# Four raw jobs open the MLP, embedding and latent-attention stages behind the post norm

**Profiler page.** One profiled execution on the slowest core, in us unless ns is written; L12 is line 12 of the kernel. 1 busy time (PEld: TensorE's weight loads), 2 busy tenths in 40 slices (PEclk: granted clock), 3 DMA queues, 4 the chain that ended last, 5 costly groups with the idle time before them and its releaser, 6 DMA issues.

```text
span 2953.9 us, 42196 instructions
## 1 busy us (share of the span) xinstructions
PE 2778.8 (94%) x13840; PEld 2158.9 (73%) x13840; DVE 1351.7 (46%) x2440; ACT 1221.1 (41%) x1879; POOL 1070.2 (36%) x809
## 2 busy tenths in 40 slices
PE   8999999899998999999989999998799999999997
PEld 6887777667666777778876888875467766888875
DVE  6345333876666676777635111225553445212132
ACT  4224433544443554545434222344353553333232
POOL 5444332433231522433343444432212212544433
PEclk9999999999999999999999999999899999999998
DMA  4322221211111311222222333321101101323322
GB/s 161 92 93 81 72 69 56 79 58 36 50 43 34 93 58 58 85 65 67 68 86 68 96 99 99 93 86 54 43 29 50 50 29 57 106 93 99 92 71 71
DMA packets 59958, 213.41 MB, mean 72 GB/s; under 512 B 6624, under 2 KB 7008, under 8 KB 59872
## 3 DMA queue, kind: packets, MB, share of 16 engines
q1 hardware_dynamic: 58064, 208.46, 22.8%
q10 hardware_dynamic: 1520, 2.75, 0.3%
q0 software_dynamic: 288, 1.05, 0.1%
HBM read 210.14 MB, written 2.10 MB: 72 GB/s over the span
## 4 chain that ended last, share of the span: by engine, by line
PE 39%; issue 37%; POOL 15%; DVE 7%; ACT 1%; DMA 0%; POOLq 0%; DVEq 0%; SPq 0%; ACTq 0%; PEldq 0%
POOL weights_low L371 15%; PE bank L1246 11%; PE bank L1248 11%; PE bank L1247 11%; DVE work L1682 2%; PE bank L1349 1%; PE bank L1027 1%; PE bank L1047 1%; DVE mixed L2257 1%; DVE work L1679 0%; DVE residual L2261 0%; DVE activations_low L451 0%; PE bank L496 0%; DVE work L931 0%; DVE work L929 0%
## 5 line engine op out<-in xcount | busy, mean ns | idle before, releaser
L371 POOL TENSOR_TENSOR weights_low<-weights_raw,weights_high 128x512 fp32r<-128x512 f32 x782 | 1041.4, 1353 | 1730.9 <-ACT weights_high L355 1711.4
L1246 PE MATMUL bank<-activations_high,weights_high 128*128 128x512 f32 x2912 | 1186.7, 408 | 37.4 <-POOL weights_low L371 13.1
L1248 PE MATMUL bank<-activations_high,weights_low 128*128 128x512 f32 x2912 | 1143.7, 393 | 0.0
L1247 PE MATMUL bank<-activations_low,weights_high 128*128 128x512 f32 x2912 | 1142.5, 392 | 0.0
L1246 PEld LDWEIGHTS bank<-activations_high,weights_high 128*128 128x128 f32 x2912 | 552.0, 190 | 179.1 <-DVE activations_low L451 22.7
L1248 PEld LDWEIGHTS bank<-activations_high,weights_low 128*128 128x128 f32 x2912 | 550.9, 189 | 117.9
L1247 PEld LDWEIGHTS bank<-activations_low,weights_high 128*128 128x128 f32 x2912 | 552.7, 190 | 109.1 <-issue 7.7
L355 ACT ACTIVATE weights_high<-weights_raw 128x1024 fp32r<-128x1024 f32 x387 | 407.3, 1054 | 351.9 <-PE bank L1248 337.3
L2706 DVE TENSOR_TENSOR mixed<-bank,mixed 128x512 f32 x64 | 44.3, 692 | 285.0 <-PE bank L1248 285.0
L2691 DVE SCALAR_TENSOR_TENSOR to_split<-bank,work 128x512 f32<-128x512 f32 x64 | 44.3, 692 | 202.3 <-ACT work L2668 202.3
L2668 ACT ACTIVATE work<-bank 128x512 f32<-128x512 f32 x64 | 38.2, 596 | 150.2 <-PE bank L1248 150.2
(11 more groups left out here) (430 smaller groups left out, 3169.1 us busy)
## 6 DMA issues: line engine op xcount, KB each, us to landing
weights_raw<-weights SPq DMA_DIRECT2D x391, 512.0 KB, 3.6
out_t<-residual SPq DMA_DIRECT2D x1, 2048.0 KB, 7.0
residual<-x_t ACTq DMA_DIRECT2D x2, 512.0 KB, 7.8
residual<-x_t POOLq DMA_DIRECT2D x2, 512.0 KB, 10.3
work<-p_t ACTq DMA_DIRECT2D x2, 512.0 KB, 3.7
const<-consts SPq DMA_DIRECT2D x1, 713.0 KB, 12.7
root<-positions ACTq DMA_DIRECT2D x2, 256.0 KB, 3.0
const<-consts SPq DMA_DIRECT2D x1, 321.0 KB, 11.7
```

Source lines behind the costliest of these rows:

```text
L371: K.nc.gpsimd.tensor_tensor(K.w_lo[:, s, part], K.raw[:, s, part], K.w_hi[:, s, part].bitcast(F32), ALU.subtract).then_inc(K.job_sems["low ...
L1246: K.nc.tensor.matmul(dst, wh, K.act_hi[:, t, :], start=k == 0, stop=False)
L1247: K.nc.tensor.matmul(dst, wh, K.act_lo[:, t, :], start=False, stop=False)
L1248: ins = K.nc.tensor.matmul(dst, wl, K.act_hi[:, t, :], start=False, stop=k == len(tiles) - 1)
```

**Timings so far.**

| what | us |
|---|---|
| median of three | 2955.11 |
| profiled execution | 2955.71, span 2953.9 |
| TensorE matmul busy | 2778.8 (94%) |
| VectorE busy | 1351.7 (46%) |
| ScalarE busy | 1221.1 (41%) |
| GpSimd busy | 1070.2 (36%) |
| TensorE busy in 1480 to 1490, the last HGRN2 head | 3.98 of 10 |
| rope projections, first to last boundary | 2086.95 to 2124.58 |
| last matmul of the last projection job starts | 2921.2 |
| one VectorE pass over a tile of 128 x 512 in the post norm | 0.747 and 0.685 |

**Reference program.**

```python
for i in range(2):
    a = rms_norm(h, pre_mix_norm[i])
    m = hgrn2_mixer(a, ...) if i == 0 else mla_mixer(a, ...)
    h = h + rms_norm(m, post_mix_norm[i])
    f = square(relu(rms_norm(h, pre_mlp_norm[i]) @ w1[i])) @ w2[i]     # 1024 -> 4096 -> 1024
    h = h + rms_norm(f, post_mlp_norm[i])
    e = p[i] @ w_ple_proj[i]                                           # 256 -> 1024
    h = h + rms_norm(sigmoid(h @ w_ple_gate[i]) * e, ple_norm[i])
# in mla_mixer: proj = a @ w_in; cq, ckv, k_rope = split(proj, 384, 256, 64)
#               cq = rms_norm(cq); ckv = rms_norm(ckv); rope on q and k; 16 heads
```

**Modification.** The MLP, embedding and latent stages take raw tiles: while the post norm of the stage before updates `X` tile by tile, ScalarE and VectorE split each tile times the weight column of the norm (or the bare tile for the gates), without the norm's own factor. Four jobs advance together over these tiles. The sum of squares of the pre norm is taken along the way on VectorE, and its factor is applied at the bank: in the MLP inside relu, in the latent stage through the norms of the query and key. The embedding's projections run ahead of its gates, the rope angles move into the embedding stage, and rope rotations trail one job behind. The last HGRN2 head takes four gate jobs instead of two, the final norm of the first block moves to the end of that stage's output, and the output is stored tile by tile.

```diff
+def raw_quad(e, c, split, stage=None, tiles=A_TILES):
+    jobs = [job_parts(e, c + r, None, tiles) for r in range(4)]
+    for k in range(DT - 1):
+        split_wait(e, split, k + 1)
+        for parts in jobs:
+            next(parts)
+    split_wait(e, split, DT)
+    for r, parts in enumerate(jobs):
+        next(parts)
+        if stage and r == 1:
+            stat_sum(e, stage)
...
+def post_act(e, step, split, tile0=0, col=None, squares=None):
...
+    for k in range(DT):
+        e.eng.wait_ge(K.sem("x_ready"), X_DONE[step] - DT + k + 1)
+        K.nc.scalar.activation(K.act_hi[:, tile0 + k, :], K.X[:, k, :], ACT.Copy, scale=col(k) if col else 1.0) \
+            .then_inc(K.sem("split_high_done"), 1)
+        if squares:
+            square_of(e, squares, k, K.X[:, k, :])
+        yield
...
 def post_dve(...):
+    for k in range(DT):
+        e.steps.step(v.scalar_tensor_tensor(K.M[:, k, :], K.M[:, k, :], K.col(weight, col0 + k), K.rstd[:, :],
+                                            ALU.mult, ALU.mult))
+        if split and k:
+            low(k - 1)
+        e.steps.wait()
+        v.tensor_tensor(K.X[:, k, :], K.X[:, k, :], K.M[:, k, :], ALU.add).then_inc(K.sem("x_ready"), 1)
+        if squares and k:
+            sum_square(e, squares, k - 1)
...
 def mlp_pe(e, name):
-    prenorm_pe(e, name, c0)
+    raw_quad(e, c0, name + "_h", name)
...
-    for r in range(2, DT):
+    for r in range(4, DT):
         job(e, c0 + r)
...
 def mlp_act(e, name, layer):
+    root_scalar(e, name, False)
+    def first(q, n, r, trip, weight=True):
+        if weight:
+            weight_high(e, c0 + r + AHEAD, trip)
+        e.eng.wait_ge(K.sem("relu_done"), q * DT + n + relus + 1)
+        e.eng.wait_ge(K.sem("split_done"), q * DT + n + y0)
+        K.nc.scalar.activation(K.y[:, 0, :], relu, ACT.Square).then_inc(K.sem("y_done"), 1)
...
+    for n in range(DT):
+        first(0, n, n % SLOTS, n // SLOTS, n > 0)
...
 def mlp_dve(e, name, layer):
+        v.scalar_tensor_tensor(relu, bank_of(e, c0 + r)[:, :], 0.0, K.rstd[:, :], ALU.max, ALU.mult) \
+            .then_inc(K.sem("relu_done"), 1)
...
 def ple_pe(e, name):
+    for k in range(2):
+        job_start(e, c0 + k)
+        for t in range(4):
+            use = PLE_USES[4 * k + t]
+            ring.claim(use, nth)
+            ring.written(product(e, c0 + k, ring.bank(use)[:, :], A_TILES[:2], 2 * t))
+            if (k, t) == (0, 1):
+                stat_sum(e, f"mlp{layer}_post")
...
+    raw_quad(e, gate, name + "_h", None, B_TILES)
+    for r in range(4, DT):
+        job(e, gate + r, None, B_TILES)
...
 def ple_act(e, name, layer):
+    weight_high(e, gate + 1)
+    projected(0)
+    root_scalar(e, f"mlp{layer}_post", False)
+    projected(1)
+    h = post_act(e, f"mlp{layer}", name + "_h", DT)
     for k in range(DT):
+        if k < DT - 2:
+            projected(k + 2)
+        take(h, 1)
+        if k in (3, 6):
+            weight_high(e, gate + 2 + k // 6)
...
 def mla_pe(e):
+    raw_quad(e, c0, "mla_h", "mla")
+    job(e, c0 + 4)
+    stat_sum(e, "mla_q")
+    job(e, c0 + 5)
+    split_wait(e, "mla_cq", 3)
...
+    for k in range(1, 4):
+        first(k)
+        done(k - 1)
+        second_of(k)
+        turn(k - 1)
...
 def hg_pe(e):
-    head(H8 - 1, 2)
+    head(H8 - 1, 4)
...
-            sync.dma_start(out.rearrange("(t p) s -> p t s", p=P), K.X[:, :, :]).then_inc(sem("stored"), 16)
+            for k in range(DT):
+                sync.wait_ge(sem("x_ready"), X_DONE[stages[-1]] - DT + k + 1)
+                sync.dma_start(out[k * P:(k + 1) * P, :], K.X[:, k, :]).then_inc(sem("stored"), 16)
```

More of the change, by code:

```diff
@@ L516, in root_scalar, with square_of, sum_square, norm_split_vector @@
         e.eng.wait_ge(K.sem("square_used"), FIRST_SQUARE[stage] + n)
-    bias = K.c("eps_squared") if stage == "hg" else K.c("eps")
-    inverse_root(e, K.rstd[:, :], K.root[:, :], K.ps[STAT_BANK][:, :], bias).then_inc(K.sem("rstd_ready"), 1)
+    bias = K.c("eps_squared") if stage in ("hg", "mla_q", "mla_kv") else K.c("eps")
+    out, tmp = K.rstd[:, :], K.root[:, :]
+    if stage in MLA_SUMS:
+        out, tmp = K.M[:, MLA_SUMS[stage], :], K.M[:, 5, :]
+    if stage == "mla":
+        tmp = K.M[:, 5, :]
+    inverse_root(e, out, tmp, K.ps[STAT_BANK][:, :], bias).then_inc(K.sem("rstd_ready"), 1)
+MLA_SUMS = {"mla_q": 6, "mla_kv": 7}
+def square_of(e, stage, k, src):
+    K, t = e.K, FIRST_SQUARE[stage] + k
+    e.eng.wait_ge(K.sem("square_used"), t - 1)
+    K.nc.scalar.activation(K.sq[:, t % 2, :], src, ACT.Square, scale=STAT_SIZE[stage][1] ** -0.5) \
+        .then_inc(K.sem("square_ready"), 1)
+def sum_square(e, stage, k):
+    K, t, v = e.K, FIRST_SQUARE[stage] + k, e.K.nc.vector
+    e.eng.wait_ge(K.sem("square_ready"), t + 1)
+    e.eng.wait_ge(K.sem("square_used"), t)
+    sq, total = K.sq[:, t % 2, :], K.M[:, MLA_SUMS[stage], :] if stage in MLA_SUMS else K.root[:, :]
+    if k:
+        ins = v.tensor_tensor(total, total, sq, ALU.add)
+    elif stage in MLA_SUMS:
+        ins = v.scalar_tensor_tensor(total, K.root[:, :], EPS, sq, ALU.mult, ALU.add)
+    else:
+        ins = v.tensor_copy(total, sq)
+    ins.then_inc(K.sem("square_used"), 1)
 def stat_vector(e, stage):
     e.eng.wait_ge(e.K.sem("rstd_ready"), STAT_NO[stage] + 1)
-def norm_split_vector(e, stage, split, source, weight, col0, n, tile0=0, free_after=None):
+def norm_split_vector(e, split, source, weight, col0, n, tile0, factor):
     K = e.K
-    if free_after is not None:
-        e.eng.wait_ge(K.job_sems["done"], free_after)
     for k in range(n + 1):
@@ L595, in stat_sum @@
     e.eng.wait_ge(K.sem("square_used"), FIRST_SQUARE[stage] + n)
-    K.nc.tensor.matmul(K.ps[STAT_BANK][:, :], K.c("ones")[:, 0:P], K.root[:, :], start=True, stop=True) \
+    total = K.M[:, MLA_SUMS[stage], :] if stage in MLA_SUMS else K.root[:, :]
+    K.nc.tensor.matmul(K.ps[STAT_BANK][:, :], K.c("ones")[:, 0:P], total, start=True, stop=True) \
         .then_inc(K.sem("sum_ready"), 1)
+def raw_quad(e, c, split, stage=None, tiles=A_TILES):
[9 more added lines that the diff above has]
+            stat_sum(e, stage)
 def renorm_vector(e, stage, c, fix_at=4):
@@ L2365, in hg_pe @@
         head(i, 4)
-    head(H8 - 1, 2)
+    head(H8 - 1, 4)
     c0 = FIRST_JOB["hg_gate"]
-    for r in range(4, DT):
+    for r in range(6, DT):
         job(e, c0 + r)
     out_pe(e, "hg_out", "hg_y")
-    post_pe(e, "hg")
+    stat_tensor(e, "hg_post")
 def hg_act(e):
@@ L2430, in head @@
             logs(i)
+        else:
+            e.eng.wait_ge(K.sem("hg_decayed"), 2 * H8)
+            gate_silu(0)
+            y_pair_scalar(e, "hg_y", 0)
+            weight_high(e, c0 + 6 + AHEAD, i)
+            gate_silu(1)
+            weight_high(e, c0 + 7 + AHEAD, i)
         for d in range(2):
@@ L2438, in head @@
             to_ends(i)
+        else:
+            y_pair_scalar(e, "hg_y", 1)
+            nc.scalar.preload_act_table_set("natural_log_exp_and_others")
         e.eng.wait_ge(K.sem("hg_o"), i + 1)
@@ L2558, in head @@
         ring.read("vt", v.tensor_copy(b.v_tok, by_block(ring.bank("vt")[:, :])))
+        if not more:
+            gated(0)
         ring.wait("at1", i)
@@ L2581, in head @@
             sums(i)
+        else:
+            gated(1)
         for d in range(2):
@@ L2610, in hg_dve, with mlp_col @@
     head(H8 - 1, False)
[L2611 to L2618, removed]
+    for t in range(2, DT):
+        gated(t)
     out_m_dve(e, "hg_out", "hg")
-    post_dve(e, "hg", "post_mix_norm_2", 0)
+    post_dve(e, "hg", "post_mix_norm_2", 0, "mlp0_h", 0, mlp_col(K, 0), "mlp0")
 HG_STEPS = 36
 TRIP = DT // SLOTS
+def mlp_col(K, layer):
+    return lambda k: K.col("pre_mlp_norm_2", layer * DT + k)
 def mlp_pe(e, name):
     c0 = FIRST_JOB[name]
-    prenorm_pe(e, name, c0)
+    raw_quad(e, c0, name + "_h", name)
     def second(q):
@@ L2650, in mlp_pe, with mlp_act, quarter @@
         second(n + 1)
-    post_pe(e, name)
 def mlp_buffers(K):
     return K.work[:, 0:S]
[L2658 to L2661, removed]
+def mlp_act(e, name, layer):
+    K, relu, c0, y0 = e.K, mlp_buffers(e.K), FIRST_JOB[name], FIRST_SPLIT[name + "_y"]
+    relus = 4 * DT * (XSTEPS[:XSTEPS.index(name)].count("mlp0"))
+    root_scalar(e, name, False)
[5 more added lines that the diff above has]
+        K.nc.scalar.activation(K.y[:, 0, :], relu, ACT.Square).then_inc(K.sem("y_done"), 1)
+        e.eng.wait_ge(K.sem("y_done"), q * DT + n + y0 + 1)
+        K.nc.scalar.activation(at(K.act_hi, n + DT), K.y[:, 0, :], ACT.Copy).then_inc(K.sem("split_high_done"), 1)
+    def quarter(q):
@@ L2670, in mlp_act @@
-                K.nc.scalar.activation(at(K.act_hi, n + DT), K.y[:, 0, :], ACT.Copy).then_inc(K.sem("split_high_done"), 1)
+                first(q, i * SLOTS + r, r, q * 2 * TRIP + i)
+    for n in range(DT):
+        first(0, n, n % SLOTS, n // SLOTS, n > 0)
+    with e.eng.Fori(0, 3) as k:
         with e.eng.Fori(0, TRIP) as i:
             for r in range(SLOTS):
```

(166 more changed lines are left out.)

345 lines of the change are left out of this document (154 added, 191 removed).

**Forecast.** TensorE was taken to bound the kernel, with gains at stage boundaries where it has no job: 11 + 14 + 18 + 18 + 6 + 8 + 9 = 84 us, so 2955 - 84 = 2871 us, range 2842 to 2900.

**Outcome.** New time over old: 0.9754, so faster.

| | us |
|---|---|
| before, median | 2955.25 |
| after, median of four | 2882.4 (2880.93 to 2883.41) |
| ratio after to before | 0.9754, 95% interval 0.9742 to 0.9766 |
| span of the profiled execution | 2953.9 before, 2879.9 after |

The kernel is 72.9 us faster; the two spans differ by 74.0 us. Both kernels run the same number of matmuls in their jobs, stage by stage, so the place of the last one of each stage shows where the 74.0 us came from. "Lead" is the start of that matmul before less its start after, and "forecast" is the term of the prediction for that stretch.

What follows compares the result with a forecast made beforehand.

Steps and rivals of the forecast that it cites:

- Five to six microseconds for each MLP: Mixer-to-MLP0 boundary and its like at MLP1: matmuls fed by the post norm itself; net 5.5 us, twice, 11 us gained.
- 11 won by the four opening jobs: MLP opening: VectorE owes each tile some 3.0 us against 2.7 us of matmuls, so four jobs end about 11 us earlier.
- 5.5 lost to the fifth job's late weights: MLP: four weight slots held until the end, fifth job's weights converted after root and first activation; about 5.5 us stall.
- Seven for each embedding stage: MLP to embedding: projections fill 10.9 of some 17 us lost, fourth gate's weights wait for tile 6; 7 us gained, twice.
- Eighteen from the embedding's last job to the latent stage: Last projection to first latent matmul: 31.9 us before, about 14 us remaining, 18 us gained.
- the 14 us for the chain behind the last gate: Embedding's end to first latent matmul: about 14 us said to remain of 31.9 us.
- Query norm 18: Latent stage: the query norm shrinks from 24 to 6 us, 18 us gained.
- last mixer head 8: Last mixer head, idle for 6.0 of 10 us, gains 8 us from two more jobs.
- tail 9: Kernel's end: each tile stored as it is done instead of one store at 2946.48, gates ending the stage; 9 us gained.
- rope projections 6: Latent stage: the rope projections gain 6 us.
- Nothing at HGRN2's start: Start of the HGRN2 stage, up to its last head: the prediction had no gain there, 0 us.
- The way in which it could end slower: Late quad weights and longer ScalarE and VectorE chains repeat in eight MLP quarters at 12 us: 96 us, 2967 us; slower 0.02.

**Why the prediction was right in the sum and wrong in its terms.**

**The main cause.** The change took TensorE's idle time out of the stage boundaries: the last matmul of the second embedding stage comes 61.7 us earlier and the span ends 74.0 us earlier, while the long middle of the latent stage gained nothing (its matmuls come 55.68 us earlier at its start and 55.71 at its end). Most of the gain depends on jobs that run while the post norm is still producing tiles. With the same kernel held at each opening until all eight tiles were split, the time was 2934.7 us against 2882.4: 52.3 of the 72.9 us were gone, some 5 of them by more matmuls at the lower clock. The largest single step was the query norm, 24.0 us between jobs before and 3.4 after. Before, in that gap, came the rope sines (2063.96 to 2066.40 on ScalarE, one table load among them), then query squares, sum, root and split, and then the same for the keys, before TensorE could start the rope projections. After, the query statistic and root are taken during the fifth and sixth job, and the key norm under the first rope projection.

**The time.** 2871 us with a range of 2842 to 2900 was forecast, 2882.4 came: inside the range, 11 us above the likeliest time. But the sum of 84 us hides terms that were off in both directions, and that it came so near is in part luck: the steps that it priced brought 65.0 us, and 9.0 came from a move that it did not price.

- *Five to six microseconds for each MLP: 11 won by the four opening jobs, 5.5 lost to the fifth job's late weights.* 3.2 us came. The opening won what was forecast: its 96th and last matmul started at 1572.47, where before it had started at 1599.86, 27.4 us earlier in a stage that began 16.5 us earlier, so 10.9 us were won where 11 was said. Two misses cancelled in this: the first matmul came 10.2 us behind the mixer's last where 8.7 was said, and then VectorE needed 2.53 us for a tile and not the 3.0 of the forecast, so that TensorE's 2.7 us set the pace. The stall of the fifth job was 5.0 us where 5.5 was said. What the sum left out is the price after the stall: the next 13 steps from matmul to matmul took 5.7 us (1577.47 to 1583.19) instead of 2.9, a further 2.8 us. With the fifth job's weights converted before the root the kernel took 2871.1 us: 11.3 us back, most of them in the two MLPs (5.3 and 5.2).
- *Seven for each embedding stage, as the fourth gate's weights are converted only behind tile 6 of the post norm.* 2.7 and 2.8 came. The cause was seen, with the third gate's weights behind tile 3 beside it; its size was not. The jobs go round tile by tile, so one job without weights stops all four: TensorE started 9 of the opening's 96 matmuls from 1919.1 on and the tenth only at 1930.4, 24.0 us after the MLP's last, again at half pace at first (0.43 us from matmul to matmul), and the fifth gate then waited 1.2 us for a bank. With those weights converted behind tiles 1 and 2 the kernel took 2862.6 us and both stages were 10.5 us shorter.
- *Eighteen from the embedding's last job to the latent stage.* 9.8 came: of 32 us, about 14 were to remain, and 22.5 did, 19.5 from the last gate to the first latent matmul and 3.0 by which the six jobs then took longer than before (35.8 instead of 32.7 us; the sums for the latent stage's norm and the query norm now lie among them, with a wait of 0.9 us for a root). The step that failed is the 14 us for the chain behind the last gate, which leave no time for engines that are late there. All four opening gates end together, near 1950, so VectorE gets its first product at 1953.6 and its 15 passes for the rope angles crowd into the rest of the stage; ScalarE waits for the products, up to 5.0 us, and comes to the sines of the angles only at 1975.6. So both are behind at the last gate, and the sum of the post norm waits 7.2 us, while in the second embedding stage, which has neither angles nor sines, that wait is 1.3 us. Moving ScalarE's sines away changed nothing (2882.6 us), as VectorE's passes there then took 1.75 us under GpSimd's weight conversions instead of 0.69. Opening with two jobs cut the 19.5 us to 11.7. That the angles are what makes VectorE late is read from the two stages; no run moves them alone.
- *Query norm 18, last mixer head 8, tail 9, rope projections 6.* 20.7, 7.6, 12.3 and 2.7 came. Some 5 us of the tail are the store: the span ends 2.5 us behind VectorE's last pass, where it had ended 7.4 us after the issue of the single store. In the rope projections TensorE's waits did fall by 6 us, from 12.0 to 6.0; why only 2.7 us came of it stays open.
- *Nothing at HGRN2's start.* 9.0 us came there, about 1 of them already ahead of the first head and within the scatter of the runs. The move of the first block's final norm was in the diff and was put at nothing without a reason. Before, eight VectorE passes (8.2 us) stood in front of the copy that the first head needs. With the norm put back there the kernel took 2889.9 us, 7.5 us more.
- *The way in which it could end slower*, late weights in every MLP quarter, did not come: the 26.8 us that TensorE waits for low weights in the MLP and embedding stages lie in six waits, one behind each MLP's opening (4.6 each) and two in each embedding's (1.8 and 7.0).

**What four jobs at a time were worth.** The raw tiles paid; four jobs on them, with the weights queued as they were, did not. With two jobs on the raw tiles and the other two behind them, nothing else altered, the kernel took 2850.6 us, 31.8 us less than with four. Four jobs hold all four weight slots until the last tile, so the next weights can only be converted after it, and they finish together, so everything behind them comes in a burst. Two jobs leave TensorE up to 0.9 us idle at a tile, but two slots are free for conversion meanwhile. How much of the 31.8 us belongs to each of the single waits is not shown: the MLP's wait and the gates' wait gave 11.3 and 19.8 us when each was removed alone, with four jobs kept. If these two added up, four jobs would take about 2851.3 us, level with two; no run has both, so it is not shown that four jobs are worse once their weights come early. Why query norm, rope and first heads are also 4.6 us shorter with two jobs stays open; no run isolates it.

**What to carry to other kernels.**

Start a stage's matmuls on tiles that the stage before is still producing, and let the norm's factor follow at the bank or in a later norm: holding the jobs back until the last tile cost 52 us here. See that the weights of the jobs behind the opening are converted in time: either open fewer jobs than there are weight slots (31.8 us here), or put the conversion in its engine's queue ahead of the root and the activations (11.3 and 19.8 us here). And price what the diff moves at a quiet place too: a block of passes taken out of a queue just ahead of a critical copy gave 7.5 us, more than the two MLP openings together (3.2 each).

**What the runs showed of the hardware.**

A wait of TensorE can cost more than its length. In the change, 5.0 us from the start of one matmul to that of the next, before the fifth MLP job, were followed by 12 steps of 0.427 us; with 1.5 us in the same place the steps stayed at 0.227. The windows of the change (length, PE busy, PEld, DVE, ACT, POOL, granted clock, DMA share, GB/s) show the granted clock:

```profile
1572.00:1578.00 6.00, 1.39 (x5) 0.88 (x4) 1.98 (x3) 4.39 (x8) 1.85 (x2) 0.87 0.00 0
1578.00:1584.00 6.00, 6.00 (x17) 4.66 (x16) 3.15 (x4) 4.27 (x7) 5.14 (x5) 0.56 0.48 130
1584.00:1590.00 6.00, 6.00 (x28) 4.97 (x27) 2.40 (x3) 3.23 (x5) 4.24 (x4) 1.00 0.59 180
```

and those of the kernel with the fifth job's weights early:

```profile
1571.00:1577.00 6.00, 4.86 (x22) 3.68 (x21) 1.99 (x3) 3.44 (x6) 2.15 (x2) 1.00 0.31 87
1577.00:1583.00 6.00, 5.43 (x24) 4.21 (x23) 3.04 (x4) 4.39 (x7) 4.31 (x4) 1.00 0.15 41
```

A mean of 0.56 over 6 us with 17 matmuls is mostly the lower of the clock's two levels, 1.2 of 2.4 GHz, and 1.00 the upper. The Trainium skill, page "TensorE: Matmul & The Clock Gate", section "Wait — 56ns, not 53.3ns?", gives 426.7 ns from start to start for 512 columns at the lower level, with which the 0.427 us agree, and 215.7 ns at the upper, where the traces here show 227 and decide.

The product of embedding and gate became slower in some of its passes. Before, one input was a PSUM bank; after, both are in SBUF, and the slowest passes take two and a half times as long. The source views (ns, minimum, median, maximum) of the line before and after:

```profile
L2776 DVE TENSOR_TENSOR mixed<-bank,mixed x16: 691/692/693, 1991.7 to 2924.6; 128x512 f32<-128x512 f32 x16
```

```profile
L2919 DVE TENSOR_TENSOR mixed<-work,mixed x16: 677/932/1781, 1953.6 to 2860.5; 128x512 f32<-128x512 f32 x16
```

Before, six of the sixteen passes ran for 0.60 to 0.74 us beside a weight conversion of GpSimd and still took 0.69 us. After, the seven passes that no conversion touches take 0.68 to 0.69 us, and eight of the other nine take 1.17 to 1.78; the one of 1.76 us at 1976.57 lies under a conversion that runs for 3.44 us from 1974.34. The Trainium skill, page "SBUF — State Buffer", section "Who interferes with whom", says that a VectorE instruction with two inputs in SBUF contends with a GpSimd instruction that reads SBUF, and one with at most one such input, outside some modes, does not. The two rows agree with it: beside GpSimd's conversions 693 ns at most with the bank, and up to 1781 with both inputs in SBUF.
